# A two-layer fp32 transformer step: another order of the first projection stage, a norm over three engines, and spread conditioning loads

## What was changed

- The chunks of the first projection come in another order: gated-attention queries, low-rank decay and keys first, then the convolution, the values and the gate. What is done after which piece is set by tables of piece numbers (`SCORE_AT`, `LEVEL_AT`, ...) instead of fixed ranges.
- The gated attention's levels follow pieces 10 to 26 instead of 21 to 37; the rotations 24 to 30 instead of 28 to 34; the twelve attention units are put at fourteen places over pieces 34 to 57 instead of one at each of pieces 44 to 58.
- The 124 taps are spread by tables: among the levels, after the recurrent state, between the heads and in the attention units. The convolution's mean is taken after piece 53 instead of 43.
- The modulated norm of a tile was two fused VectorE operations for `t`, two ScalarE copies to `h_hi` and two VectorE operations for `h_lo`. Now VectorE makes the whole value in `xr` (one product with the reciprocal root, held in PSUM, and two operations by segment), ScalarE rounds it in one operation, and GpSimd subtracts for `h_lo`. In the first layer the products are made before the last conditioning vector has come.
- The decay's bias and absolute value, the first copy of the gated attention, several small copies, and the conditioning rows go from VectorE to ScalarE. Sigmoid times product for the output gate becomes one Silu with its table loads.
- The conditioning tiles of each layer are asked for one (at places two) per weight piece; the seven of the last vector come beside the branch pieces instead of all ahead of the output pieces.

```diff
 RAW, SPL = 2, 4
-IN_CHUNKS = ([(C_CG, 256), (C_CA, 256), (C_CG + 256, 256), (C_CA + 256, 256), (C_GG, 256), (C_GG + 256, 256),
-              (C_LR, 2 * RANK), (C_GQ, 256), (C_GK, 256), (C_GV, 256), (C_GV + 256, 256),
+IN_CHUNKS = ([(C_GQ, 256), (C_LR, 2 * RANK), (C_GK, 256), (C_CG, 256), (C_CG + 256, 256), (C_CA, 256), (C_CA + 256, 256),
+              (C_GV, 256), (C_GV + 256, 256), (C_GG, 256), (C_GG + 256, 256),
               (C_DQ, 256), (C_DQ + 256, 256), (C_DK, 256), (C_DK + 256, 256), (C_DV, 256), (C_DV + 256, 256)]
              + [(C_GATE + 256 * i, 256) for i in range(12)])
+K_GQ, K_LR, K_GK, K_CG, K_CA, K_GV, K_GG, K_DQ, K_DV, K_GATE = 0, 1, 2, 3, 5, 7, 9, 11, 15, 17
...
+PAIR_OF = [c % 2 for c in range(27)] + [0, 0]
+MEAN_AFTER, VAR_AFTER = 53, 55
+SCORE_AT = [34, 35, 37, 39, 40, 42, 44, 45, 47, 49, 51, 53, 55, 57]
+SCORES = {p: u for u, p in enumerate(SCORE_AT)}
+HEAD_SUM_AT = [41, 46, 52]
+SELF_AT = 6
+LEVEL_AT = [10, 12, 14, 16, 17, 20, 21, 23, 26]
...
+GATE_LOAD = [1, 2, 3, 5, 6, 7, 8, 9]
+GATE_AT = [0, 1, 2, 4, 5, 6, 6, 8]
+EARLY_LOAD = [4, 5, 6, 7, 8, 14, 14, 15, 15, 16, 16, 17, 17, 20, 20, 21]
+EARLY_AT = [10, 10, 11, 11, 12, 12, 13, 13, 16, 16, 17, 17, 17, 18, 19, 19]
+TURN_AT = [9, 15, 21]
+TAKE_ACT = [11, 16, 23]
...
+ROTATE_AT = [24, 26, 28, 30]
+PROMPT_KEYS_AT = 33
...
+LEVEL_TAPS = [1, 6, 8, 7, 7, 8, 7]
+STATE_TAPS = 11
+OUT_TAPS = [0, 6, 5, 3]
+MAX_TAPS = [1, 2, 0, 2, 2, 3, 1, 2, 0, 2, 2, 1]
+WEIGHT_TAPS = [0, 5, 6, 0, 6, 3, 2, 6, 6, 2, 6, 8]
...
                         mod_late(late_at[l, 2, KD - 1])
-                    if 4 <= s <= 16:
-                        if s == 4:
-                            sp.wait_ge(*x_ready.at(l, KD))
-                            sp.wait_ge(masks_v.sem, 1)
-                        for i in ((0, 1, 2) if s == 4 else (3, 4) if s == 5 else (s - 1,)):
+                    if s == EARLY_LOAD[0]:
+                        sp.wait_ge(*x_ready.at(l, KD))
+                        sp.wait_ge(masks_v.sem, 1)
+                    for i in range(2 * KD):
+                        if EARLY_LOAD[i] == s:
                             mod_early(early_at[l, 3, 0] + i)
...
-                sp.wait_ge(*pv_done.at(l, 12))
-                sp.wait_ge(*o_lo.at(l, 2))
-                sp.wait_ge(*kv_out.at(l, 32))
-                for k in range(LATE):
-                    mod_late(late_at[l, 5, k])
+                    if n == 5:
+                        sp.wait_ge(*pv_done.at(l, 12))
+                        sp.wait_ge(*o_lo.at(l, 2))
+                        sp.wait_ge(*kv_out.at(l, 32))
+                    if n >= 5:
+                        mod_late(late_at[l, 5, n - 5])
                 for s in range(N_WO):
...
             pool.sem_inc(lo_ready.sem, RAW)
-            for g in range(DEPTH * PIECES // 4):
-                for j in range(4):
-                    pool.wait_ge(raw_full[j % RAW].sem, g * (16 * 4 // RAW) + 16 * (j // RAW + 1))
-                    pool.wait_ge(hi_ready.sem, g * 4 + (j + 1 + RAW))
-                    nc.gpsimd.tensor_tensor(m["w_lo"][:, j], m["w_raw"][:, j % RAW], m["w_hi"][:, j].bitcast(F32),
-                                            ALU.subtract).then_inc(lo_ready.sem, 1)
+            def low(n):
+                pool.wait_ge(raw_full[n % RAW].sem, 16 * (n // RAW + 1))
+                pool.wait_ge(hi_ready.sem, n + 1 + RAW)
+                nc.gpsimd.tensor_tensor(m["w_lo"][:, n % SPL], m["w_raw"][:, n % RAW], m["w_hi"][:, n % SPL].bitcast(F32),
+                                        ALU.subtract).then_inc(lo_ready.sem, 1)
+            def h_low(l, which):
+                for k in range(KD):
+                    if which == 0 and k == 6:
+                        low(l * PIECES + RAW)
+                    pool.wait_ge(*h_hi_ready.at(l, KD * which + k + 1))
+                    nc.gpsimd.tensor_tensor(m["h_lo"][:, k, :], m["xr"][:, k, :], m["h_hi"][:, k, :].bitcast(F32),
+                                            ALU.subtract).then_inc(h_lo_ready.sem, 1)
+            for l in range(DEPTH):
+                for s in range(PIECES):
+                    if s == RAW:
+                        h_low(l, 0)
+                    if s == FI0 + SPL:
+                        h_low(l, 1)
+                    if s != RAW:
+                        low(l * PIECES + s)
...
+                                pe.wait_ge(mod_out.sem, vec_at[l, 3 + i // KD])
+                            mod_mm(l, 3 + i // KD, i % KD)
+                    if s == 5:
+                        pe.wait_ge(*evacuated(l, K_LR))
+                        pe.wait_ge(*wa_in.at(l, 32))
+                        for i in range(4):
+                            for tt in range(NT):
+                                ins = mm(ps[:, 4 + tt, P * i:P * i + P], m["wa"][:, i // 2, P * (i % 2):P * (i % 2) + P],
+                                         m["lrT"][:, tt * P:tt * P + P], start=True, stop=True)
+                        ins.then_inc(z_done.sem, 1)
+                    if s == SELF_AT:
+                        level(-1)
+                    if s in LEVEL_AT[:LEVELS]:
+                        level(LEVEL_AT.index(s))
+                    if s in LEVEL_AT[LEVELS:]:
+                        whole(LEVEL_AT.index(s) - LEVELS)
...
+                    if s == MEAN_AFTER:
                         conv_mean()
-                    if s == 45:
+                    if s == VAR_AFTER:
...
+                    if s in SCORES:
+                        u = SCORES[s]
+                        if u >= 2:
+                            values(u - 2)
+                        if 1 <= u <= 12:
+                            weights_T(u - 1)
+                        if u < 12:
+                            scores(u)
...
-                    fn(m["rstd"][:], m["rstd"][:], ACT.Exp, scale=-0.5).then_inc(rstd_a.sem, 1)
+                    fn(ps[:, 4 * which + 2, 0:T], m["rstd"][:], ACT.Exp, scale=-0.5).then_inc(rstd_a.sem, 1)
                 def h_high(which, tiles):
                     for k in tiles:
                         act.wait_ge(*t_ready.at(l, 2 * (KD * which + k + 1)))
-                        for j, cols in enumerate((slice(0, TP), slice(TP, T))):
-                            fn(m["h_hi"][:, k, cols], m["t"][:, k % 2, cols], ACT.Identity,
...
-                def norm_t(which, k):
-                    if k >= 2:
-                        dve.wait_ge(*h_lo_ready.at(l, 2 * (KD * which + k - 1)))
+                def times_rstd(which, k):
+                    done(v.tensor_tensor(m["xr"][:, k, :], m["x"][:, k, :], ps[:, 4 * which + 2, 0:T], ALU.mult), scaled)
+                def modulate(which, k):
                     for j, cols in SEGS:
-                        done(v.scalar_tensor_tensor(m["t"][:, k % 2, cols], m["x"][:, k, cols], m["eff"][:, which, k, j:j + 1],
-                                                    m["rstd"][:, cols], ALU.mult, ALU.mult), t_ready)
-                def norm_low(which, k):
-                    dve.wait_ge(*h_hi_ready.at(l, 2 * (KD * which + k + 1)))
-                    for j, cols in SEGS:
-                        v.scalar_tensor_tensor(m["h_lo"][:, k, cols], m["t"][:, k % 2, cols],
-                                               m["mod"][:, 24 * which + k, j:j + 1],
-                                               m["h_hi"][:, k, cols].bitcast(F32), ALU.add, ALU.subtract
-                                               ).then_inc(h_lo_ready.sem, 1)
+                        v.tensor_scalar(m["xr"][:, k, cols], m["xr"][:, k, cols], m["eff"][:, which, k, j:j + 1],
+                                        m["mod"][:, 24 * which + k, j:j + 1], ALU.mult, ALU.add).then_inc(t_ready.sem, 1)
                 def modulated_norm(which):
                     dve.wait_ge(*rstd_a.at(l, 2 * which + 2))
-                    norm_t(which, 0)
-                    for k in range(1, KD):
-                        norm_t(which, k)
-                        norm_low(which, k - 1)
-                    norm_low(which, KD - 1)
+                    for k in range(KD):
+                        times_rstd(which, k)
+                        modulate(which, k)
...
+                        times_rstd(0, k)
+                    mod_take(0, 1)
+                    mod_put(0, 1)
+                dve.wait_ge(mod_out.sem, vec_at[l, 1] + 1)
                 mod_final(0, 16)
                 mod_gain(0)
-                modulated_norm(0)
+                if l == 0:
+                    for k in range(KD):
+                        modulate(0, k)
+                else:
+                    modulated_norm(0)
...
                 build(0)
                 build(1)
-                copy_level(-1)
+                dve.wait_ge(*copied.at(l, 3))
                 multiply(0)
                 multiply(1)
                 for i in range(2, ROUNDS):
                     build(i)
-                    taps(10)
+                    if i == 2:
+                        conv_gate(0)
+                    if i == 3:
```

(124 more changed lines are left out.)

438 lines of the change are left out of this document (208 added, 230 removed).

## The computation

```python
def trunk_layer(x, cond, l, lw, ctx, rope):
    mod = (jax.nn.silu(cond) @ lw['w_mod'] + lw['b_mod'])[:, None, :]
    sh1, sc1, g1, sh2, sc2, g2 = jnp.split(mod, 6, axis=-1)
    h = rmsnorm(x, lw['norm1_g']) * (1.0 + sc1) + sh1
    proj = h @ lw['w_in']                                # 1024 x 7200
    gq, gk, gv, gg, glr, cu, dq, dk, dv, gates = jnp.split(proj, SPLIT_IDX, axis=-1)
    o_gla, s_f, s_b = gla_branch(gq, gk, gv, gg, glr, ...)   # gated linear attention, both directions
    o_conv = conv_branch(cu, ...)                            # 31 taps, 512 channels, layernorm, silu
    o_diff = diff_attention(rope(dq), rope(dk) + cache, dv + cache, lam)
    ga, gb, gc = jnp.split(jax.nn.sigmoid(gates), N_BRANCH, axis=-1)
    merged = ga * (o_gla @ wb[:o1]) + gb * (o_conv @ wb[o1:o2]) + gc * (rmsnorm(o_diff) @ wb[o2:])
    x = x + g1 * (merged @ lw['w_out'])
    h2 = rmsnorm(x, lw['norm2_g']) * (1.0 + sc2) + sh2
    a, b = jnp.split(h2 @ lw['w_ffn_in'], 2, axis=-1)
    return x + g2 * ((jax.nn.silu(a) * b) @ lw['w_ffn_out'])
```

## Baseline

| | |
|---|---|
| median of 3 runs | 1645.58 us (1644.45 to 1649.77) |
| the profiled execution | 1645.08 us |
| its span | 1643.1 us |
| TensorE matmul busy | 1490.1 us (91%), 9085 instructions |
| VectorE busy | 756.4 us (46%), 1048 |
| ScalarE busy | 577.7 us (35%), 763 |
| GpSimd busy | 746.4 us (45%), 292 |
| DMA | 208.65 MB, mean 127 GB/s |

### Its profile

One profiled execution on the slowest core, in us unless ns is written; L12 is line 12 of the kernel. 1 busy time (PEld: TensorE's weight loads), 2 busy tenths in 40 slices (PEclk: granted clock), 3 DMA queues, 4 the chain that ended last, 5 costly groups with the idle time before them and its releaser, 6 DMA issues.

```text
span 1643.1 us, 22476 instructions
## 1 busy us (share of the span) xinstructions
PE 1490.1 (91%) x9085; PEld 1371.3 (83%) x9085; DVE 756.4 (46%) x1048; ACT 577.7 (35%) x763; POOL 746.4 (45%) x292
## 2 busy tenths in 40 slices
PE   5799778989998999999989979789899899999998
PEld 2688778878898799999968768778789879999997
DVE  2349999244474412210041889962445641212002
ACT  2322332344553433333232233223446243333321
POOL 1343474323345355555534445533334535555551
PEclk8899899999999999999989989999999999999999
DMA  8853222322254355553337422232222533343431
GB/s 315 282 196 90 78 73 75 94 74 65 90 180 128 126 175 187 167 200 128 122 105 252 133 78 77 77 90 71 65 77 90 205 103 120 125 128 128 124 122 63
DMA packets 161262, 208.65 MB, mean 127 GB/s; under 512 B 9228, under 2 KB 135176, under 8 KB 161160
## 3 DMA queue, kind: packets, MB, share of 16 engines
q1 hardware_dynamic: 161160, 207.22, 39.2%
HBM read 204.05 MB, written 3.15 MB: 126 GB/s over the span
## 4 chain that ended last, share of the span: by engine, by line
PE 61%; DVE 25%; ACT 5%; DMA 4%; issue 3%; POOL 1%; SPq 0%; DVEq 0%; ACTq 0%; POOLq 0%
PE ps L596 18%; PE ps L598 17%; PE ps L597 17%; DVE conv_acc L1389 9%; PE ps L548 2%; DVE fac L1518 2%; DMA w_raw<-in_w_out_dram 2%; PE ps L563 2%; POOL w_lo L519 1%; DVE attn L1532 1%; DVE t L1353 1%; DVE fac L1495 1%; DVE prefix L1469 1%; ACT w_hi L1056 1%; DVE mx L1621 1%
## 5 line engine op out<-in xcount | busy, mean ns | idle before, releaser
L519 POOL TENSOR_TENSOR w_lo<-w_raw,w_hi 128x1024 fp32r<-128x1024 f32 x288 | 746.2, 2594 | 867.9 <-ACT w_hi L1056 674.9
L596 PE MATMUL ps<-h_hi,w_hi 128*128 128x384 f32 x1600 | 561.1, 351 | 30.4 <-DVE h_lo L1359 18.7
L597 PE MATMUL ps<-h_lo,w_hi 128*128 128x384 f32 x1600 | 543.6, 340 | 0.0
L598 PE MATMUL ps<-h_hi,w_lo 128*128 128x384 f32 x1600 | 543.5, 340 | 0.0
L1056 ACT ACTIVATE w_hi<-w_raw 128x1024 fp32r<-128x1024 f32 x200 | 211.0, 1057 | 494.5 <-PE ps L598 395.2
L596 PEld LDWEIGHTS ps<-h_hi,w_hi 128*128 128x128 f32 x1600 | 307.3, 192 | 61.3 <-issue 29.4
L597 PEld LDWEIGHTS ps<-h_lo,w_hi 128*128 128x128 f32 x1600 | 307.5, 192 | 1.8
L598 PEld LDWEIGHTS ps<-h_hi,w_lo 128*128 128x128 f32 x1600 | 306.7, 192 | 0.0
L1270 ACT ACTIVATE w_hi<-w_raw 128x1024 fp32r<-128x1024 f32 x88 | 93.4, 1061 | 244.7 <-PE ps L598 228.1
L1389 DVE SCALAR_TENSOR_TENSOR conv_acc<-conv_in,cw,conv_acc 128x399 f32<-128x399 f32 x240 | 177.1, 813 | 0.1
L1676 DVE TENSOR_TENSOR sq<-sq,ps 128x768 f32<-128x768 f32 x22 | 21.0, 954 | 273.3 <-PE ps L598 273.3
(11 more groups left out here) (226 smaller groups left out, 1729.3 us busy)
## 6 DMA issues: line engine op xcount, KB each, us to landing
w_raw<-in_w_in_dram SPq DMA_DIRECT2D x112, 512.0 KB, 3.6
w_raw<-in_w_ffn_in_dram SPq DMA_DIRECT2D x88, 512.0 KB, 3.5
mod_late<-in_w_mod_dram SPq DMA_DIRECT2D x64, 512.0 KB, 5.7
w_raw<-in_w_ffn_out_dram SPq DMA_DIRECT2D x44, 512.0 KB, 3.7
mod_early<-in_w_mod_dram SPq DMA_DIRECT2D x32, 512.0 KB, 5.2
w_raw<-in_w_branch_dram SPq DMA_DIRECT2D x24, 512.0 KB, 3.4
w_raw<-in_w_out_dram SPq DMA_DIRECT2D x16, 512.0 KB, 3.4
out_dram<-stage SPq DMA_DIRECT2D x6, 256.0 KB, 2.3
```

The source lines that it names most:

```text
L519: nc.gpsimd.tensor_tensor(m["w_lo"][:, j], m["w_raw"][:, j % RAW], m["w_hi"][:, j].bitcast(F32), ALU.subtract).then_inc(lo_ready.sem, 1)
L596: mm(out, hi[:, at:at + P], rhs[0][:, k, :], start=start, stop=False)
L597: mm(out, hi[:, at:at + P], rhs[1][:, k, :], start=False, stop=False)
L598: ins = mm(out, lo[:, at:at + P], rhs[0][:, k, :], start=False, stop=stop)
```

## Forecast, written ahead of the run

TensorE was taken to set the time nearly everywhere, starved in each layer where gated-attention levels and 80 taps share VectorE. Terms 54 + 15 + 9 + 8 + 2 - 8 = 80 us gave 1565 us, between 1528 and 1607 us.

## Measured

The kernel now needs 5.6% less time.

The changed kernel takes 1554.25 us (median of 4 runs, 1552.03 to 1554.88) against 1646.64 us beside it: 92.4 us less, a ratio of 0.9435 with the 95% interval 0.9416 to 0.9454. The profiled execution's span is 1550.2 us against 1643.1 us.

A forecast was written before the change was run, and what follows sets the result against it.

The forecast's parts named there:

- idle time at levels and rotations: Two stretches where levels and 80 taps share VectorE: 54 of TensorE's 57.9 us idle time expected back.
- busy time at the lower clock, both stages: Same two stretches, granted clock 0.89 and 0.87: 15 of about 20 us lost to the clock expected back.
- waits for attention weights: TensorE's waits for attention weights, 12.1 us before, should give 9 us.
- the norm's waits: Norm's waits, 18.7 us, give about 8: VectorE loses half the chain, GpSimd's 384-column subtraction should take about 1 us.
- conditioning loads and their turns: Spreading the conditioning loads gives some 2 us.
- new stalls: 8 us set against the gain: convolution's mean and variance at the stage's very end, GpSimd's weight split behind the norm.
- The late convolution: Mean and variance at the stage's end: part of the 8 us stalls; in the slower case, holds up the branches.
- The way to a slower kernel that the forecast named: TensorE waits at each level, late convolution delays branches: some 35 us more per layer, about 1655 us; slower's chance 0.06.

## Review

### Why the forecast time held, and which of its steps missed

**The main cause.** In the kernel before, VectorE had the levels of the gated attention and 68 of the 124 convolution taps of a layer to do in the same stretch; it was busy for 119.28 of 120 us there and TensorE for 91.66. Another 12 taps stood directly ahead of its first operation on the decay, with which the levels begin. The change leaves 44 taps among the levels, none ahead of them, and puts 80 into later pieces. With 84 taps among the levels and all else of the change kept, the kernel took 1595.8 us instead of 1554.3: these 40 taps cost 41.6 us there. TensorE's waits for the levels then rose from 8.7 to 35.9 us, and VectorE was busy for 19.96 of 20 us where TensorE was for 12.28. That the place of the taps matters is shown by this; how much of the whole 92.4 us it makes is not, since 84 taps are 16 more than the kernel before had there. It is a question of when VectorE works and not of how much: its busy time in a projection stage is 255.2 us before and 252.7 us after.

**The places are part of it.** The forecast counted the earlier start of the levels in the same term as the taps; the runs set them apart. With the taps alone spread in the kernel before, the time was 1631.3 us, 15.8 us less: the rotations' wait fell by 17.9 us, but 14.0 us of new waits came at the state and the first head, which followed close behind the levels. With the levels also moved further from the decay's product it was 1620.1 us, and the first level's wait fell from 22.8 to 4.6 us. Both runs left the 12 taps ahead of the decay in place. TensorE's product of the decay was ready 7.7 us before VectorE took it up behind these taps, so they may be the larger part of each 11.4 us wait for the first level; no run tested it. The changed kernel has no tap ahead of its levels and ends their products after piece 26 instead of 37, which leaves pieces behind them for the taps. With the decay's product two pieces later in the changed kernel it took 1563.5 us, 9.2 us more. TensorE's new wait, 17.1 us, was for a conditioning copy on ScalarE, and 7.7 us of an older wait went; about 6 us of the new one in each layer would have been a wait for the first level even with the copy in time (an estimate from the trace). So the run bounds what the early decay is worth and doesn't measure the level's own wait.

**Term by term**, forecast and then measured, in us less, from TensorE's waits in the two traces:

| term | forecast | measured |
|---|---|---|
| idle time at levels and rotations | 54 | 40.8 (57.2 to 16.4) |
| busy time at the lower clock, both stages | 15 | 30.7 |
| waits for attention weights | 9 | 9.5 (12.1 to 2.6) |
| the norm's waits | 8 | -2.0 (18.7 to 20.7) |
| conditioning loads and their turns | 2 | 9.9 (17.0 to 7.1) |
| new stalls | -8 | -3.1 |
| smaller waits, not forecast | 0 | 7.1 (the rest of 92.9) |
| sum, by the spans | 80 | 92.9 |

- *The levels and rotations* were right in place and too large by a quarter. The forecast took 80 taps to share the levels' stretch, of which 44 stay, so 29 us less work for VectorE. Only 68 stood there, and 24 taps at 813 ns are 20 us. After the change the levels still wait 8.7 us, and the small product ahead of them, which now comes early, waits 7.7 us for ScalarE's copy of the queries and keys.
- *The clock* was the term that was most too small. The forecast took 15 of about 20 us lost in two stretches of 230 us in all. But the clock fell elsewhere in the stages too: over the whole stages it was 0.94 and 0.93 before and is 0.98 and 0.98 after. The busy time fell from 345.5 to 331.8 us and from 343.7 to 326.8 us. In the first stage the product with the clock is 324.8 before and 325.2 after, so within the rounding of the clock all of it is clock and none is work.
- *The norm* is the step that failed. The reasoning was that VectorE, freed of one half of the chain, would hand on its tiles faster, and that GpSimd's subtraction would take 1 us. It takes 1.06 us, but VectorE's two operations on the tile take 1.36 us beside it instead of 0.67. A tile comes every 1.86 us, where the old chain on VectorE alone needed 0.87 + 0.75 us and the gaps, about 1.7 us. With the subtraction back on VectorE and all else of the change kept, the kernel took 1541.1 us, 13.2 us less than the change, with the waits for the low part at 16.4 us. So giving the subtraction to GpSimd costs time; the other parts of the new norm (the whole value in one tile, one rounding on ScalarE) were not tried by themselves.
- *The conditioning loads* were too small by 8 us: 9.1 us of waits for early tiles are gone altogether, and 7.9 us for the rows' turn became 0.6 us and 6.5 us of waits for ScalarE's copies.
- *The late convolution* was feared and did nothing: TensorE waits 4.1 us in its variance, before and after. New are 3.1 us at the squares of the gated attention's heads. The way to a slower kernel that the forecast named, 35 us more of waits in each layer, would by its own sum have given 1565 + 70 = 1635 us and not 1655 us, so still a little faster than before; it did not come.

With the attention units at fourteen consecutive pieces instead of spread over twenty-four, the kernel took 1564.1 us, 9.8 us more. That is near the 9.5 us of waits for the attention weights that went, but its trace shows only 6.8 us more of them (9.4 instead of 2.6 us), so the agreement is in part chance. The forecast time was 1565 us and the measured one 1554.3. The sum of 80 us was near 92.4 because a term too large by 13 us and one wrong by 10 us, with the wrong sign, were more than made up for by the clock, the loads and small waits. The main mechanism was right; that the errors cancelled so far is luck.

**What stays open.** The parts don't add up by themselves: 41.6 us for the taps' places (with 16 taps more among the levels than before the change), 9.8 us for the units and 9.2 us for two pieces of the decay's distance leave some 32 us, and 13.2 us more to be made up for the norm. The traces give 30.7 us of the whole to the clock, and no run tells which waits it belongs to. How much the new order of the chunks alone would bring, with the old division of work among the engines, was not tried, nor was the kernel before without the 12 taps ahead of the decay.

The Trainium skill, "SBUF — State Buffer", section "SBUF: two separate sides", says that VectorE and GpSimd arbitrate for one pair of ports as an exclusive lock, held by whichever instruction comes first, and that only a VectorE operation in a 2-port mode is touched by it, or one with two SBUF inputs against a GpSimd operation that reads SBUF. This case's trace agrees: the tensor-scalar operation on 256 columns takes 1009 ns in the mean beside GpSimd's subtractions and 471 ns without them, while the product with one operand in PSUM takes 546 and 548 ns.

### What to carry to other kernels

When a stretch is held up by an engine that also does a job nobody waits for there, such as convolution taps, move that job to pieces where the engine is idle, and first make such pieces by starting the critical chain early; moved without room behind the chain, it makes new waits (14.0 us here, where 17.9 us went). Count the clock over the whole stage and not over the worst stretch alone: here 60.0 us less of idle time went with 30.7 us less of busy time. Before giving half of a fine-grained chain to GpSimd, look whether VectorE's operations beside it lengthen; here the half left behind took 0.69 us more for each tile, and the subtraction taken away is 0.55 us on VectorE.

### What the runs showed of the hardware

- VectorE's `tensor_scalar` on fp32 in SBUF (128x256) took 1009 ns in the mean with GpSimd subtracting beside it and 471 ns with GpSimd only splitting weights now and then; the product of an SBUF and a PSUM operand (128x384) took 546 and 548 ns in the same two kernels.
- The taps (128x399, all operands in SBUF) took 813 ns in the mean before, 851 ns in the changed kernel and 751 ns with 84 of them among the levels. Eight of them in a row took 4.44 us, 0.55 us each, from 143.20 us on; the weight split that GpSimd began beside them at 145.88 us then took 5.67 us instead of 2.4 us. Either engine can be the one that is slowed down.
- GpSimd's fp32 subtraction took 1.06 us for 384 columns, VectorE's 0.55 us.
